# Which partition of its tile a routed row is placed on, in a mixture-of-experts layer

### Which function is being tuned?

```python
def hier_moe(h, w_grp, b_grp, w_exp, b_exp, w_gate, w_up, w_down):
    ...
    logit_e = logit_e[jnp.arange(n), grp]
    p_e, e_idx = lax.top_k(jax.nn.softmax(logit_e, axis=-1), TOPK_EXP)
    gate = p_g * p_e / jnp.sum(p_e, axis=-1, keepdims=True)
    eid = (grp[:, None] * EXP_PER_GROUP + e_idx).reshape(-1)
    order = jnp.argsort(eid)
    tok = order // TOPK_EXP
    xs = t[tok]
    sizes = jnp.bincount(eid, length=N_EXPERTS).astype(jnp.int32)
    a = lax.ragged_dot(xs, w_gate, sizes)
    u = lax.ragged_dot(xs, w_up, sizes)
    y = lax.ragged_dot(jax.nn.silu(a) * u, w_down, sizes)
    y = y * gate.reshape(-1)[order][:, None].astype(y.dtype)
    return jax.ops.segment_sum(y, tok, num_segments=n).reshape(b, s, d)
```

### What does the change do?

The constant row that places are compared with is permuted. Where it was 0, 1, 2, ... 63, it is now 0, 8, 16, ... 56, 1, 9, ... 57, and so on. The row with rank r goes to place 8 * (r mod 8) + r div 8: ranks 0 to 7 go to partitions 0, 8, ... 56, ranks 8 to 15 to partitions 1, 9, ... 57, and the second halves 64 partitions above. Nothing on the chip is added or taken away.

```diff
     e = np.arange(N_EXP, dtype=f)
-    route = np.concatenate([e, e * R, (OVER - 1 - e) * R, 0 * e, np.arange(R), np.arange(N_TABLE),
+    in_slot = np.arange(R).reshape(8, R // 8).T.reshape(-1)
+    route = np.concatenate([e, e * R, (OVER - 1 - e) * R, 0 * e, in_slot, np.arange(N_TABLE),
                             R * np.arange(1, 9)])
```

### Where does the old version spend its time?

One profiled execution on the slowest core, in us unless ns is written; L12 is line 12 of the kernel. 1 busy time (PEld: TensorE's weight loads), 2 busy tenths in 40 slices (PEclk: granted clock), 3 DMA queues, 4 the chain that ended last, 5 costly groups with the idle time before them and its releaser, 6 DMA issues.

```text
span 2644.1 us, 26058 instructions
## 1 busy us (share of the span) xinstructions
PE 2263.1 (86%) x9986; PEld 1455.1 (55%) x9986; DVE 848.0 (32%) x1448; ACT 571.9 (22%) x828; POOL 299.1 (11%) x519
## 2 busy tenths in 40 slices
PE   6999889999899998989999977878777777777774
PEld 5646667787777877777878863323222222222221
DVE  3356556223564236655352332000000010000002
ACT  4202443323332232333132220110000100000002
POOL 0031000000332003320000000111111111111110
PEclk9999999999999999999999998999999999999997
DMA  4222212233222332224444476999999999999995
GB/s 168 69 72 80 69 60 87 72 96 88 80 80 80 96 96 80 75 85 179 156 152 150 161 276 240 412 416 415 415 415 415 412 413 414 412 409 410 406 403 229
DMA packets 138833, 584.50 MB, mean 221 GB/s; under 512 B 20144, under 2 KB 22320, under 8 KB 84864
## 3 DMA queue, kind: packets, MB, share of 16 engines
q1 hardware_dynamic: 116288, 525.51, 51.8%
q10 hardware_dynamic: 12432, 38.22, 3.8%
q0 software_dynamic: 10032, 19.66, 2.8%
HBM read 560.78 MB, written 39.85 MB: 227 GB/s over the span
## 4 chain that ended last, share of the span: by engine, by line
PE 57%; DMA 19%; SPq 9%; DVE 8%; ACT 4%; issue 3%; POOL 1%; ACTq 0%; POOLq 0%; DVEq 0%
PE bank L612 29%; DMA mem<-w_up 17%; PE bank L633 10%; SPq L403 9%; PE bank L829 9%; PE bank L737 2%; ACT parts L951 1%; DVE parts L1250 1%; DMA mem<-x_rows,mem 1%; PE bank L784 1%; PE bank L723 1%; DMA mem<-x 1%; DVE mem L1429 1%; PE bank L887 1%; PE bank L788 1%
## 5 line engine op out<-in xcount | busy, mean ns | idle before, releaser
L612 PE MATMUL bank<-parts 128*128 128x512 f32 x3648 | 871.1, 400 | 20.0 <-ACT mem L1082 6.3
L612 PEld LDWEIGHTS bank<-parts 128*128 128x128 f32 x3648 | 697.0, 192 | 174.2 <-issue 10.4
L829 PE MATMUL bank<-streamed,mem 128*64 128x512 f32 x896 | 420.7, 622 | 93.1 <-DMA streamed<-w_up 75.3
L1250 DVE TENSOR_TENSOR parts<-mem,parts 128x1024 fp32r<-128x1024 f32 (+1 forms) x208 | 262.5, 1264 | 686.0 <-ACT parts L951 684.2
L830 PE MATMUL bank<-streamed,mem 128*64 128x512 f32 x896 | 421.8, 624 | 0.0
L829 PE MATMUL bank<-mem 128*64 128x512 f32 (+1 forms) x672 | 320.1, 625 | 115.3 <-DMA mem<-w_up 105.9
L951 ACT ACTIVATE parts<-mem 128x1024 fp32r<-128x1024 f32 (+1 forms) x208 | 218.2, 1050 | 836.3 <-PE bank L612 520.4
L830 PE MATMUL bank<-mem 128*64 128x512 f32 (+1 forms) x672 | 321.9, 628 | 0.0
L829 PEld LDWEIGHTS bank<-streamed,mem 128*64 128x64 f32 x896 | 122.2, 143 | 351.9 <-issue 351.8
L829 PEld LDWEIGHTS bank<-mem 128*64 128x64 f32 x672 | 92.3, 146 | 322.2 <-issue 315.3
L633 PE MATMUL bank<-parts 128*128 128x512 f32 x1152 | 265.4, 392 | 3.1 <-DVE parts L1250 3.1
(11 more groups left out here) (237 smaller groups left out, 1781.4 us busy)
## 6 DMA issues: line engine op xcount, KB each, us to landing
streamed<-w_down SPq DMA_DIRECT2D x128, 1024.0 KB, 26.7
mem<-w_gate SPq DMA_DIRECT2D x80, 1024.0 KB, 28.4
mem<-w_up SPq DMA_DIRECT2D x80, 1024.0 KB, 29.3
mem<-w_in SPq DMA_DIRECT2D x136, 512.0 KB, 3.5
streamed<-w_gate SPq DMA_DIRECT2D x48, 1024.0 KB, 27.7
streamed<-w_up SPq DMA_DIRECT2D x48, 1024.0 KB, 28.2
mem<-w_o SPq DMA_DIRECT2D x32, 512.0 KB, 3.7
gates<-mem ACTq DMA_DIRECT2D x10, 1024.0 KB, 4.0
```

The lines of the kernel that those rows point to most:

```text
L612: last = nc.tensor.matmul(banks[bank + f][:, :], lhsT=ww[:, kk, f * P:(f + 1) * P], rhs=xx[:, k, :], start=k == 0 and i == 0, stop=k == CK ...
L829: nc.tensor.matmul(bank[0:R, :], lhsT=weights[0], rhs=first, start=k == 0, stop=k == ks - 1)
L1250: V.tensor_tensor(low, at(RING + n % SLOTS * CHUNK, width), high.bitcast(F32), ALU.subtract) \
```

### What were the times without the change?

| what | value |
|---|---|
| time, median of three runs | 2645.3 us (2644.14 to 2645.96) |
| profiled execution, its own time | 2645.92 us |
| its span | 2644.1 us |
| TensorE busy, share of the span | 86% |
| moved by DMA in all | 584.50 MB, 221 GB/s on average |
| the queue of SyncE's loads (q1) | 525.51 MB, 51.8% of 16 engines' span |
| GpSimd's queue (q0) | 19.66 MB, 2.8% of 16 engines' span |

### What happened to the run time?

Slower: a run takes 1.1% more time than it did.

The changed kernel takes 2674.31 us, median of four runs (2673.6 to 2675.51), against 2645.21 us before (also the median of four, one run more than in the table above): 29.1 us more, a ratio of 1.0111 with a 95% interval of 1.0093 to 1.0128. It is slower.

What follows compares the result with a forecast made beforehand. The prediction took weight loads in the experts' stage, paced by the busiest DMA engines, as the bound. Spreading gathered and scattered rows was to gain 25 us: 2645 - 25 = 2620 us, between 2588 and 2665 us.

Steps and rivals of the forecast that it cites:

- the stage of the experts is bound by the loads of weights: Where the experts run, w_up loads set the pace: TensorE waits 177.5 us in 900, weight packets take 91.9% of DMA time.
- nothing but the share of each engine in the gathers and scatters changes: No instruction or byte is added; only the partitions of gathered and scattered rows move, and so the DMA engines carrying them.
- each engine serves eight neighbouring partitions: In the gathers and scatters, half the DMA engines then carry up to 128 us; spreading evenly takes up to 64 us off.
- The doubt raised against the gain: The two DMA queues' shares sum to 98.3%, so at most 17 us idle on average; a large imbalance would leave more.
- Cutting the gain from 64 to 25 us: In the experts' stage, the gain was placed between 17 and 64 us, at 25 us, since two queues' packets may overlap.
- The way to the other side that was named: Engines serve smaller repeating partition groups; steps of eight double 64 us on half, about 35 us shows: 2680 us; slower, 0.24.
- the landing of the gather is off the path: In the experts' stage, the gather's landing of 10.3 us was claimed not to set the pace.

### Why was the prediction wrong?

The cause of the outcome: the DMA engines serve the partitions in groups of four that repeat after 32, so places eight partitions apart all fall on every second engine. Counted over the 32 experts, the fullest engine carries 239 rows of a half in place of 174, and at 0.486 us for each (159 ns in the gather and 327 ns in the accumulating scatter) 65 more rows are 31.6 us; measured were 29.1 us, by which the stretch from the first to the last gather grew too, from 994.0 to 1023.1 us. Five placements line up with the rows of the fullest engine:

```
placement               in turns  four apart  before   eight apart  packed
fullest engine, rows    136       143         174      239          256
time, us                2631.42   2632.06     2645.21  2674.31      2683.5
```

(Four apart puts successive rows of an expert on partitions 0, 4, ... 28, then 1, 5, ... 29. In turns is the change with its rows moved by four partitions in every second tile, so that the loaded half of the engines alternates; packed puts each eight successive rows on one group, partitions 0-3 with 32-35, then 4-7 with 36-39, and so on. Before was measured again beside these runs, 2646.85 us.)

From 143 to 256 rows that is 51.4 us for 113 rows, 0.455 us a row, near the 0.486 of the packets. From 136 to 143 rows the time hardly moves (0.6 us, where 3.4 would be expected); why stays open.

Point by point:

- That the stage of the experts is bound by the loads of weights, and that nothing but the share of each engine in the gathers and scatters changes, was right. The bytes are equal, TensorE waits for w_up as before (176.5 us in 900, before 177.5), and the rate fell, from 412 to 395 GB/s between 1900 and 2500 us. The granted clock fell with it, from 0.95 to 0.92; with the rows four apart the kernel is faster than before at 0.94, so the clock alone does not explain the times.
- The step that failed: that each engine serves eight neighbouring partitions, so that the rows on partitions 0 to 31 and 64 to 95 load half of the engines and the change spreads them. It is the other way round. They were on all 16 engines already, and the change put them on half. The trace of before held this: a scatter of 31 rows runs from first to last packet in 2.3 us, where 8 rows on one engine, which sends a packet of the scatter every 0.627 us, need 7 * 0.627 = 4.4 us. With the ranks packed in eights on partitions 0-3 with 32-35, 4-7 with 36-39 and so on, the kernel took 2683.5 us; were an engine eight neighbouring partitions, its fullest would have had 256 rows, as many as before, and the time should have stayed at 2645. The Trainium skill (DMA: Bandwidth & Descriptors, The descriptor swizzle) has the rule engine = 8 * (partition >> 6) + ((partition >> 2) & 7), and the times of all five placements bear out its grouping of the partitions.
- The doubt raised against the gain, that the shares of the two queues add up to 98.3% and so leave little idle time, could not tell whether the engines were unevenly loaded. With the change the rows of the eight engines of a half run from 239 down to 17, and the shares still add up to 97.9% (91.7% and 6.2%). Cutting the gain from 64 to 25 us for it had no ground in either direction.
- The way to the other side that was named, groups of partitions that repeat so that steps of eight fall on every second engine, was the true one, and its 2680 us is near the 2674.31 measured. It took the load before as even, which it was not quite: the fullest engine had 174 rows where 128 would be even, and spreading the rows four apart (143) brought the kernel to 2632.06 us. Its size, 35 us, was an estimate of how much of 64 us would show, and that it came so near is in part luck; counting rows by engine gives 31.6.
- That the landing of the gather is off the path was right. It grew from 10.3 to 11.5 us with the change, and with the loaded half of the engines changing from tile to tile it is 11.6 us while the kernel takes 2631.42 us. What counts is the total of an engine over more than one tile. A load lands some 29 us after its issue, so as much is queued ahead, which would even out what one tile of 31 us does; the depth of the queue was not varied.

### What carries over to other kernels?

Where a stream of loads keeps all DMA engines busy, as here, expect another transfer to be paid by the engine that carries most of it over many steps, and count its packets by engine before moving data between partitions. On this kernel's indirect transfers of 128 partitions the count goes by (partition div 4) mod 8, with 16 engines for the two halves: spreading rows four partitions apart gave 2632.06 us, eight apart 2674.31, neighbours 2645.21. Taking turns among engines does as well as an even spread (2631.42 us), so an imbalance may stand if it moves on soon enough: here with every tile, about 31 us, while some 29 us of loads were queued. Longer turns were not tried. A small idle share of the queues is no sign that the engines are evenly loaded.

### What did the runs show of the hardware?

- An engine takes 327 ns for a 4 KB packet of an accumulating scatter and 159 ns for one of a plain gather; an 8 KB packet of weights takes 309 to 312 ns. The accumulating packet takes about as long as two gather packets of the same bytes. One reads HBM and the other adds into it, and no run here separates the addition from the direction.
- Idle DMA engines hardly show in the shares. Between 1900 and 2500 us the share was 1.00 with the change and 1.02 with the balanced placements, at 395 and 414 GB/s. Part of the lost time sits in the packets: between 1800 and 2500 us the 8 KB packets of weights that took over 340 ns have together, above 312 ns each and averaged over 16 engines, 25.6 us with the change, 31.1 us with the rows packed in eights, 3.8 us before, and none in the two balanced placements (four apart, and eight apart in turns). A long packet there is a sign of engines out of step; that it is an engine waiting for work was not shown.
